# Loading each attention bias tile of a mixer stage by two DMAs of 64 and 10 rows instead of one of 74

## The diff under test

The bias of a unit is fetched by two DMAs, of rows 0 to 63 and of rows 64 to 73, into the same tile. Both count on the same semaphore, 16 each, so VectorE waits for 32 a unit rather than 16. Nothing else differs: the number of bytes, the tiles and the order on every engine are the same, with one more DMA on SyncE behind each of 16.

```
             def load_bias(n):
                 if n >= 3:
                     sp.wait_ge(biased, n - 2)
-                sp.dma_start(bias[n % 3][0:QT, :], io["bias"][n]).then_inc(bias_in[n % 3], 16)
+                for rows in (slice(0, QT // 16 * 16), slice(QT // 16 * 16, QT)):
+                    sp.dma_start(bias[n % 3][rows, :], io["bias"][n][rows, :]).then_inc(bias_in[n % 3], 16)
...
             def add_bias(n):

                 dve.wait_ge(scored, n + 1)
-                dve.wait_ge(bias_in[n % 3], 16 * (n // 3 + 1))
+                dve.wait_ge(bias_in[n % 3], 32 * (n // 3 + 1))
```

## What the kernel has to compute

```
def row_block(args):
    qr, kb, vb, br = args
    s_loc = jnp.einsum('bqhd,bkhd->bhqk', qr, kb).astype(jnp.float32) * scale + br[None]
    s_ctx = jnp.einsum('bqhd,bphd->bhqp', qr, k_ctx).astype(jnp.float32) * scale
    p = jax.nn.softmax(jnp.concatenate([s_loc, s_ctx], axis=-1), axis=-1).astype(v.dtype)
    return (jnp.einsum('bhqk,bkhd->bqhd', p[..., :n_loc], vb)
            + jnp.einsum('bhqp,bphd->bqhd', p[..., n_loc:], v_ctx))
...
x = x + g1 * (concat(o_att, o_ml) @ w_out)
h = rmsnorm(x, norm2_g) * (1 + sc2) + sh2
x = x + g2 * conv_ffn(h, w_up, conv_w, conv_b, w_down)
```

## The kernel as it stood

| | us |
|---|---|
| median of 3 runs | 535.76 (534.29 to 536.6) |
| the profiled execution: its time | 534.23 |
| the same: span of its slowest core (core 1) | 532.4 |
| the same: spans of the other cores | 526.2 to 530.9 |

### Its profile

How to read it: one execution, slowest core, us unless ns; L and a number is a source line. 1 busy time by engine, 2 the same in 40 slices (tenths; PEclk the granted TensorE clock), 3 DMA queues, 4 the chain that set the end, 5 groups by cost and what they waited for, 6 DMA issues and landing times. The chain is left out here.

```text
span 532.4 us, 7961 instructions; the slowest of 8 cores (526.2 to 532.4 us)
## 1 busy us (share of the span) xinstructions
PE 471.5 (89%) x2881; PEld 396.8 (75%) x2881; DVE 377.0 (71%) x722; ACT 255.8 (48%) x490; POOL 83.6 (16%) x57
## 2 busy tenths in 40 slices
PE   0859999999999999999999756756989999999997
PEld 0214688888889988887886534456989999998997
DVE  2449798766989737502998424653779999999993
ACT  2645341550037724313324332332668888888760
POOL 0023150000001021203420000433000323232200
PEclk9998899999999999999999987766979999999999
DMA  8998749043749914402201223235929877777741
GB/s 230 324 271 257 230 128 333 34 142 99 235 158 269 343 63 158 159 0 72 104 2 71 84 85 115 83 93 185 338 92 300 291 236 251 225 245 233 218 176 47
DMA packets 26184, 92.90 MB, mean 174 GB/s; under 512 B 2836, under 2 KB 3732, under 8 KB 25632
## 3 DMA queue, kind: packets, MB, share of 16 engines
q1 hardware_dynamic: 25264, 90.41, 52.0%
q10 hardware_dynamic: 720, 1.45, 1.1%
q0 software_dynamic: 160, 0.52, 0.3%
HBM read 90.41 MB, written 1.96 MB: 173 GB/s over the span
## 5 line engine op out<-in xcount | busy, mean ns | idle before, releaser
L242 DVE TENSOR_TENSOR low_slices<-raw_slices,high_slices 128x512 fp32r<-128x512 f32 x89 | 57.6, 697 | 8.5 <-ACT high_slices L235 8.3
L235 ACT ACTIVATE high_slices<-raw_slices 128x512 fp32r<-128x512 f32 x94 | 54.6, 624 | 8.7 <-PE pj_unit L269 4.0
L813 DVE SCALAR_TENSOR_TENSOR pj_mod_acc<-raw_slices,keep_csilu,pj_mod_acc 128x512 f32<-128x512 f32 x56 | 42.1, 751 | 11.4 <-DMA raw_slices<-in_stream 5.5
L269 PE MATMUL fi_acc<-fi_h,more_high_slices 128*128 128x296 f32 x172 | 45.5, 353 | 2.1 <-DVE fi_h L1719 2.1
L269 PE MATMUL fi_acc<-fi_h,high_slices 128*128 128x296 f32 x180 | 45.1, 340 | 0.0
L1534 POOL TENSOR_TENSOR fi_g<-fi_gx,fi_g 128x296 fp32r<-128x296 f32 x11 | 25.7, 2337 | 110.9 <-ACT fi_g L1663 110.9
L266 PE MATMUL fi_acc<-fi_h,low_slices 128*128 128x148 f32 x180 | 41.4, 235 | 1.5 <-DVE low_slices L242 1.5
L242 DVE TENSOR_TENSOR more_low_slices<-raw_slices,more_high_slices 128x512 fp32r<-128x512 f32 x59 | 37.2, 684 | 6.5 <-ACT more_high_slices L235 3.8
L242 POOL TENSOR_TENSOR low_slices<-raw_slices,high_slices 128x512 fp32r<-128x512 f32 x14 | 24.0, 1721 | 113.4 <-DVE high_slices L233 76.5
L266 PE MATMUL fi_acc<-fi_h,more_low_slices 128*128 128x148 f32 x172 | 40.4, 240 | 0.7 <-DVE more_low_slices L242 0.7
L266 PEld LDWEIGHTS fi_acc<-fi_h,low_slices 128*128 128x128 f32 x180 | 34.1, 191 | 2.2 <-DVE low_slices L242 2.2
(11 more groups left out here) (308 smaller groups left out, 1308.8 us busy)
## 6 DMA issues: line engine op xcount, KB each, us to landing
raw_slices<-in_stream SPq DMA_DIRECT2D x129, 512.0 KB, 5.7
more_raw_slices<-in_stream SPq DMA_DIRECT2D x22, 512.0 KB, 5.7
tokens<-in_xT SPq DMA_DIRECT2D x4, 1024.0 KB, 12.9
mx_bias<-in_bias SPq DMA_DIRECT2D x16, 222.0 KB
fi_x<-in_x_own SPq DMA_DIRECT2D x1, 592.0 KB, 5.0
mx_state<-in_start SPq DMA_DIRECT2D x1, 516.0 KB, 4.6
out_new_state<-mx_state SPq DMA_DIRECT2D x1, 516.0 KB
out_new_v<-values SPq DMA_DIRECT2D x1, 512.0 KB
```

Source lines behind the costliest of these rows:

```text
L235: eng.activation(self.parts(i)[0], raw, ACT.Copy).then_inc(self.hi_act, 1)
L242: eng.tensor_tensor(lo, self.raw_at(PLACE["w", i]), hi.bitcast(F32), ALU.subtract)\
L269: mm = pe.matmul(out, a[0], b, start=first, stop=last)
L813: dve.scalar_tensor_tensor(out=to, in0=raw, scalar=csilu[:, k:k + 1], in1=to, op0=ALU.mult, op1=ALU.add).then_inc(w.mod_used, 1)
```

## Forecast, written ahead of the run

Two DMA engines serving each 74-row bias load, and delaying the weight stream, were taken as the bound; addition 2 to `finish` falls from 76.4 to 46.35 us, execution to 504.1, plus 1.5 to the median: 505.7 us, range 500 to 519.

## On the chip

The kernel now needs 5.8% less time.

| | us |
|---|---|
| before, median of 4 runs on this chip | 535.41 (534.29 to 536.6) |
| after, median of 4 runs | 504.1 (503.46 to 504.9) |
| ratio | 0.9415, 95% interval 0.9401 to 0.9429 |
| the profiled execution after | 503.46, its span 501.7 (core 3) |
| predicted | 505.7 (500 to 519) |

Lines of the changed kernel behind L1116 are one higher than before.

What follows compares the result with a forecast made beforehand.

Steps and rivals of the forecast that it cites:

- What bounds the kernel: Attention: a 74-row bias load uses two DMA engines, 4.54 us a bias, and the weight stream's pairs wait behind it.
- Unit 2 to 3: From the bias addition of unit 2 to that of unit 3: tile already there, 1.6 us as before.
- Units 3 to 10: Seven units at TensorE's 2.47 us, plus two `head_sums` and additional VectorE steps: 19.9 us instead of 36.4.
- Units 10 to 15: Five units at VectorE's 2.76 us plus 0.76 at n = 11: 14.6 us instead of 28.2; TensorE's bound from below 12.4.
- The tail: From addition 15 to `finish`, ended by GpSimd's last four low halves: 10.25 us, no gain.
- The sum: From addition 2 to `finish`: 46.35 us against 76.4, 30.1 us less.
- The check from the waits: VectorE's idle time in the attention: of 39.2 us, 30.1 go and the rest becomes waits for TensorE.
- The clock rival: TensorE's clock stays low in units 3 to 15, up to 4.87 us a unit: 511 to 531 us, chance 0.08.
- the stream: Weight stream late next in the attention, three waits of 3 to 4 us: 516 us (511 to 520), chance 0.06.
- The cover for a pair: Stream pair issued after additions 8, 10, 12, needed two units later: some 6.5 to 7 us, hidden at 5.7.
- Nothing: Bias loads of 64 and 10 rows stay on two engines, 4.54 us as now: 535.8 us, chance 0.05.
- slower: 64 rows stay on two engines, the 10 go to one of them, 5.14 us a unit: 543.7 us, chance 0.03.

Runs made afterwards that it cites:

- the run again: The changed kernel itself, unaltered, measured once more on another chip beside two kernels with 80-row bias loads: 505.23 us, ratio 0.9408 to the kernel before.

## Looking back

### Why the prediction was right, and where a size was off

**What bounds the kernel.** Confirmed: two engines. The rows per engine, the split of 37 + 37 and the packet counts of five row layouts all follow from equal shares of whole rows. 64 rows went to 16 engines and 10 to 10, as taken.

**Unit 2 to 3.** Forecast 1.6 us, measured 291.08 - 289.75 = 1.33.

**Units 3 to 10.** Forecast 19.9 us, measured 311.21 - 291.08 = 20.1. TensorE's 2.47 us a unit and the additional steps held.

**Units 10 to 15.** Forecast 14.6 us, measured 324.08 - 311.21 = 12.9. This is the term that was mis-sized. One unit of the kernel before, n = 11 at 2.76 us, was taken for all five, and two of them have no `mod_slice` of 1.56 us. In unit 10 it is the first of a block, L1403 with 0.47 us (312.16), and unit 10 to 11 took 1.78 us. In unit 12 GpSimd is idle for most of L1406, which takes 0.81 us (317.39), and unit 12 to 13 took 2.16. Together that is 1.6 us of the 1.7. The trace of before shows both, in units 10 and 12:

```profile
327.23 0.47 DVE L1402 TENSOR_SCALAR keep_o_gate<-raw_slices,keep_csilu 128x512 f32<-128x512 f32 x1
...
337.97 0.73 DVE L1405 SCALAR_TENSOR_TENSOR keep_o_gate<-raw_slices,keep_csilu,keep_o_gate 128x512 f32<-128x512 f32 x1
```

TensorE's 2.47, the prediction's bound from below, doesn't hold for these two units, as its scores had been done ahead; for the five together its 12.4 us do.

**The tail.** Forecast 10.25 us, measured 334.3 - 324.08 = 10.2.

**The sum.** 46.35 us forecast from addition 2 to `finish`, 44.5 measured. `finish` took 167.4 us against 167.7, and as forecast moved as a whole. That the span came so near, 501.7 against 502.3 us, is in part luck: the 1.85 us of the stage and the 0.3 us of `finish` were nearly made up for by the 1.5 us by which addition 2 came later, for which the prediction has no term. The other 1 us of the 1.6 is the step from that execution to the median of the runs, taken as 1.5 us and measured as 0.6.

**The check from the waits.** 9.1 us of VectorE's waits (39.2 - 30.1) were to be left, turned to TensorE; it was 7.1 (5.7 + 1.4), and 5.7 of it is put down to L1206, the old L1205. But the two idle times of the earlier trace rows were read as two costs, and the run with the bias on a queue of its own shows that they were one resource. The sum didn't go by them, so the time wasn't off.

**The rivals.** The clock rival falls: 1.00 in both windows of the attention. So does the stream at the size it was given: L233's wait is 1.4 us at 180 GB/s, and the waits for it in unit 12 that some cores show stay within 1.6 us. The cover for a pair was estimated too long: the pairs due at n = 8, 10 and 12 were issued 4.9 to 5.3 us before VectorE was ready to use them on core 3 (307.38 to 312.65, 313.40 to 318.25, 318.62 to 323.74), not 6.5 to 7 us. "Nothing" and "slower" fall with the packet counts. That "slower" could happen, and much worse than the 543.7 us priced, shows in the split of 37 + 37: its mechanism, both DMAs on the same engine, is real, but for row counts other than 64.

### What to carry to other kernels

Look at the row count of a load before its size: here the rows went to the largest number of engines up to 16 that divides them, so 74 rows had two engines and 80, with more bytes, had 16; pad to a multiple of 16, or split so that the large part is one. The sign in a profile is a DMA share that stays at a small multiple of 1/16 while an engine waits for "issue". And two waits in a list of groups may be one resource: before adding them up, work out what serves both.

### What the runs showed that wasn't expected

Two DMAs for a bias keep SyncE longer than one on 16 engines. First the row of SyncE's bias loads of the kernel before (ns, minimum, median, maximum), then of the changed one, then of the one with 80 rows:

```profile
L1116 SPq DMA_DIRECT2D mx_bias<-in_bias x16: 233/233/833, 246.7 to 338.0; - x16
```

```profile
L1117 SPq DMA_DIRECT2D mx_bias<-in_bias x32: 471/574/623, 248.2 to 317.9; - x32
```

```profile
L1116 SPq DMA_DIRECT2D mx_bias<-in_bias x16: 312/312/742, 249.3 to 318.4; - x16
```

A bias of 74 rows on two engines takes 0.233 us to issue, one of 80 rows on 16 engines 0.312 us, the pair of 64 and 10 rows above 1 us. Most issues stand where SyncE waits for VectorE in any case. But the pair of the stream due at n = 10 stands behind the bias of unit 13. On core 5 of the run again SyncE began that bias at 312.10 and the stream's pair at 313.30, 1.2 us later; with 80 rows, on core 3, it was 310.71 and 311.12, 0.4 us. This pair holds the slice of unit 12 that the changed kernel waits for on some cores and the one of 80 rows doesn't, so padding is the better of the two here. The 0.8 us are too few for the longest of these waits, 1.56 us; what part the issues have in them and what part the traffic of the second DMA, no run tells apart. Why two DMAs that each move less take longer to issue than the one of 80 rows stays open too.
